# Two orders of matmuls in a streaming encoder step: score pieces of two key maps, and a recurrence with its normaliser as a 129th column

## The edit

Attention: `att_scores` issues the matmuls of both maps alternately, piece by piece of up to 512 keys (first piece of map 0, first of map 1, second of map 0, ...), and both masks behind all pieces. There is one wait for `a_exp` in place of two, for the later of the two exponentials.

Recurrence: the state drops its zero blocks (128 partitions by 4 pairs by 129 columns). The numerator of a head is 64 partitions of `QI` times 129 columns of the state, and its scores times 129 columns of `VC`; the two heads of a pair use the two halves of the array in turn for the first of these. The sums lie in banks 0 and 1 (three heads each) and, for the last pair, in banks 2 and 5, so the wait for `output` of the chunk before (`c_y`), which reads bank 5, moves from the contribution to the last pair of the numerator. The contribution is one matmul a head of 64 weight columns, with its output on the lower or upper 64 partitions. ScalarE's `chunk_out` has four copies for the numerator and four small ones for the normaliser, whose column VectorE copied before; the denominator waits for these. The update is one fused multiply-add a pair out of PSUM, in place of a decay and four adds. The transposed gate rows move within bank 2, `turn_out` and `turn_in` wait for the new counts, and the memsets and the state's loads and stores follow the new shape. The diff, cut to its core:

```diff
-            CB = sb("CB", [P, NPAIR, 2, DV + 1], F32, sc)
-            CS = sb("CS", [P, NPAIR, 2, DV + 1], F32, sc)
+            CB = sb("CB", [P, NPAIR, DV + 1], F32, sc)
+            CS = sb("CS", [P, NPAIR, DV + 1], F32, sc)
...
+            def summed(self, h, w=DV + 1):
+                o = (h // 2 if h < 6 else 0) * (DV + 1)
+                return PS[self.f, h % 2 if h < 6 else 2 + 3 * (h % 2), o:o + w]
...
-                pe.wait_ge(sem("c_hn"), 2 * C.n + 2)
-                pe.wait_ge(sem("c_qn"), C.n + 1)
+                pe.wait_ge(sem("c_hn"), 4 * C.n + 4)
+                pe.wait_ge(sem("c_qn"), 4 * C.n + 4)
...
-                pe.transpose(PS[C.f, 2, 0:H], RC[:, 0, C.f], ident[0:H, 0:H])
-                pe.transpose(PS[C.f, 2, H:2 * H], RC[:, 1, C.f], ident[0:H, 0:H]).then_inc(sem("c_turned"), 1)
+                pe.transpose(PS[C.f, 2, 496:496 + H], RC[:, 0, C.f], ident[0:H, 0:H])
+                pe.transpose(PS[C.f, 2, 496 + H:512], RC[:, 1, C.f], ident[0:H, 0:H]).then_inc(sem("c_turned"), 1)
...
-                    b, o = p // 2, 256 * (p % 2)
-                    pe.matmul(PS[C.f, b, o:o + 256], QI[:, p, C.f], S[:, p, :, 0:DV], start=True, stop=False,
-                              skip_group_check=True)
-                    pe.matmul(PS[C.f, 2, 2 * p:2 * p + 2], QI[:, p, C.f], S[:, p, :, DV], start=True, stop=False,
-                              skip_group_check=True)
+                    if p == NPAIR - 1:
+                        pe.wait_ge(sem("c_y"), C.n + 2)
+                    for a in range(2):
+                        r = slice(64 * a, 64 * a + 64)
+                        pe.matmul(C.summed(2 * p + a), QI[r, p, C.f], S[r, p, :], start=True, stop=False,
+                                  skip_group_check=True)
+                    for a in range(2):
+                        mm = pe.matmul(C.summed(2 * p + a), SD[C.f, 2 * p + a, C.f], VC[C.f, 2 * p + a, :],
+                                       start=False, stop=True, skip_group_check=True)
+                mm.then_inc(sem("c_num"), 1)
+
+            def contribution(C):
+
+                pe.wait_ge(sem("c_kw"), C.n + 1)
+                for p in range(NPAIR):
                     for a in range(2):
                         h = 2 * p + a
-                        pe.matmul(PS[C.f, b, o + a * P:o + a * P + P], SD[C.f, h, C.f], VC[C.f, h, 0:DV],
-                                  start=False, stop=True, skip_group_check=True)
-                        mm = pe.matmul(PS[C.f, 2, h:h + 1], SD[C.f, h, C.f], VC[C.f, h, DV:DV + 1],
-                                       start=False, stop=True, skip_group_check=True)
-                mm.then_inc(sem("c_num"), 1)
-
-            def contribution(C):
-
-                pe.wait_ge(sem("c_y"), C.n + 2)
-                pe.wait_ge(sem("c_kw"), C.n + 1)
-                for p in range(NPAIR):
-                    k = KN[C.f, p * P:p * P + P]
-                    pe.matmul(PS[:, 3 + p // 2, 256 * (p % 2):256 * (p % 2) + 256], k, VC[C.f, 2 * p:2 * p + 2, 0:DV],
-                              start=True, stop=True)
-                    mm = pe.matmul(PS[:, 5, p:p + 1], k, VC[C.f, 2 * p, DV:DV + 1], start=True, stop=True)
+                        mm = pe.matmul(PS[64 * a:64 * a + 64, 3 + p // 3, (p % 3) * (DV + 1):(p % 3 + 1) * (DV + 1)],
+                                       KN[C.f, h * DK:(h + 1) * DK], VC[C.f, h, :], start=True, stop=True,
...
             def turn_out(C, last=False):
 
+                pe.wait_ge(sem("c_qn"), 4 * C.n + 8)
                 if last:
-                    pe.wait_ge(sem("c_upd"), 5 * C.n + 10)
+                    pe.wait_ge(sem("c_upd"), 4 * C.n + 8)
...
-                for m in range(2):
-                    r = slice(64 * m, 64 * m + 64)
-                    back = 1 if t.i in (0, 4, 5, 6, 7, 8) else 2
-                    if not (first and t.i < back and t.hp == 0):
-                        pe.wait_ge(sem("a_exp"), 2 * t.n + (m + 1 - 2 * back))
-                    if t.i == 0 and m == 0:
-                        pe.wait_ge(bank_free, 3 * t.h + (RING + G_Q + 3))
-                        pe.wait_ge(sem(f"k_in{t.hp}"), 16 * t.h + (32 - 16 * t.hp))
-                    if t.sample:
-                        if m == 0:
-                            pe.wait_ge(sem("kc_in"), t.h + 1)
-                        pe.sem_inc(sem("sample_step"), 1)
-                    q = QQ[r, t.hp, t.q0:t.q0 + t.L]
-                    for c in range(0, t.keys, 512):
-                        w = min(512, t.keys - c)
-                        masked = not t.sample and c + w == t.keys
-                        mm = pe.matmul(PS[t.f, t.bank(m, c), 0:w], q, KK[r, t.hp, t.k0 + c:t.k0 + c + w],
-                                       start=True, stop=not masked, skip_group_check=True)
-                        if masked:
-                            mm = pe.matmul(PS[t.f, t.bank(m, c), w - P:w], MA[r, :], MB[r, :], start=False, stop=True,
-                                           skip_group_check=True)
-                    mm.then_inc(sem("a_scores"), 1)
+                back = 1 if t.i in (0, 4, 5, 6, 7, 8) else 2
+                if not (first and t.i < back and t.hp == 0):
+                    pe.wait_ge(sem("a_exp"), 2 * t.n + (2 - 2 * back))
+                if t.i == 0:
+                    pe.wait_ge(bank_free, 3 * t.h + (RING + G_Q + 3))
+                    pe.wait_ge(sem(f"k_in{t.hp}"), 16 * t.h + (32 - 16 * t.hp))
+                if t.sample:
+                    pe.wait_ge(sem("kc_in"), t.h + 1)
+                    pe.sem_inc(sem("sample_step"), 1)
+                for c in range(0, t.keys, 512):
+                    w = min(512, t.keys - c)
+                    for m in range(2):
+                        r = slice(64 * m, 64 * m + 64)
+                        mm = pe.matmul(PS[t.f, t.bank(m, c), 0:w], QQ[r, t.hp, t.q0:t.q0 + t.L],
+                                       KK[r, t.hp, t.k0 + c:t.k0 + c + w], start=True,
+                                       stop=t.sample or c + w < t.keys, skip_group_check=True)
+                        if t.sample and c + w == t.keys:
+                            mm.then_inc(sem("a_scores"), 1)
+                if not t.sample:
+                    w = t.keys - (t.keys - 1) // 512 * 512
+                    for m in range(2):
+                        r = slice(64 * m, 64 * m + 64)
+                        pe.matmul(PS[t.f, t.bank(m, t.keys - 1), w - P:w], MA[r, :], MB[r, :], start=False, stop=True,
+                                  skip_group_check=True).then_inc(sem("a_scores"), 1)
 
             def att_turn(t):
 
...
-                for b in range(2):
-                    act.activation(HN[C.f, 4 * b:4 * b + 4, :], PS[C.f, b, :].rearrange("p (h e) -> p h e", h=4), ACT.Copy)\
-                        .then_inc(sem("c_hn"), 1)
-                act.wait_ge(sem("c_hn"), 2 * C.n + 4)
+                for a in range(2):
+                    act.activation(HN[C.f, a:6:2, :], PS[C.f, a, 0:3 * (DV + 1)].rearrange("p (h e) -> p h e", h=3)[:, :, 0:DV],
+                                   ACT.Copy).then_inc(sem("c_hn"), 1)
+                for a in range(2):
+                    act.activation(HN[C.f, 6 + a, :], PS[C.f, 2 + 3 * a, 0:DV], ACT.Copy).then_inc(sem("c_hn"), 1)
+                for a in range(2):
+                    act.activation(C.number(2)[:, a:6:2], PS[C.f, a, DV:3 * (DV + 1):DV + 1], ACT.Copy)\
+                        .then_inc(sem("c_qn"), 1)
+                for a in range(2):
+                    act.activation(C.number(2)[:, 6 + a:7 + a], PS[C.f, 2 + 3 * a, DV:DV + 1], ACT.Copy).then_inc(sem("c_qn"), 1)
+                act.wait_ge(sem("c_hn"), 4 * C.n + 8)
...
-                dve.wait_ge(sem("c_num"), C.n + 1)
-                dve.tensor_copy(C.number(2), PS[C.f, 2, 0:H]).then_inc(sem("c_qn"), 1)
-                dve.wait_ge(sem("c_qn"), C.n + 2)
+                dve.wait_ge(sem("c_qn"), 4 * C.n + 8)
                 cl(C, 1, dve.scalar_tensor_tensor(C.number(4), C.number(2), -1.0, C.number(2), ALU.mult, ALU.max))
                 cl(C, 2, dve.tensor_tensor(C.number(4), C.number(4), C.number(1), ALU.max))
                 cl(C, 3, dve.reciprocal(C.number(3), C.number(4)))
 
             def update(C):
 
-                S, u0 = C.state, 5 * C.n + 5
-                s3 = S[:, :, :, :].rearrange("p q a b -> p q (a b)")
-                dve.tensor_tensor(s3, s3, DEC4[:, :].unsqueeze(2).to_broadcast([P, NPAIR, 2 * (DV + 1)]), ALU.mult)\
-                    .then_inc(sem("c_upd"), 1)
+                S = C.state
                 dve.wait_ge(sem("c_kv"), C.n + 1)
-                dve.wait_ge(sem("c_upd"), u0 + 1)
-                for a in range(2):
-                    r = slice(64 * a, 64 * a + 64)
-                    out = S[r, :, a, 0:DV].rearrange("p (b q) e -> p b q e", b=2)
-                    new = PS[r, 3:5, :].rearrange("p b (q x e) -> p b q x e", q=2, x=2)[:, :, :, a, :]
```

(15 more changed lines are left out.)

18 lines of the change are left out of this document (8 added, 10 removed).

## The computation

```python
def mlstm_chunk(carry, inp):
    c0, n0, m0 = carry
    ...
    s = jnp.einsum('blhd,bshd->bhls', q, k) * jnp.exp(dmat - m[..., None])
    inter = jnp.exp(a - m)
    num = jnp.einsum('bhls,bshe->bhle', s, v) + inter[..., None] * jnp.einsum('blhd,bhde->bhle', q, c0)
    qn = jnp.sum(s, axis=-1) + inter * jnp.einsum('blhd,bhd->bhl', q, n0)
    h = num / jnp.maximum(jnp.abs(qn), jnp.exp(-m))[..., None]
    ...
    c1 = decay[..., None, None] * c0 + jnp.einsum('bhs,bshd,bshe->bhde', w_last, k, v)
    n1 = decay[..., None] * n0 + jnp.einsum('bhs,bshd->bhd', w_last, k)
...
def diff_attn_core(q, k, v, qpos, kpos, lam):
    s = jnp.einsum('bqhcd,bkhcd->bchqk', q.astype(jnp.float32), k.astype(jnp.float32)) * (HD_B ** -0.5)
    allowed = (kpos[None, :] // CHUNK) <= (qpos[:, None] // CHUNK)
    p = jax.nn.softmax(jnp.where(allowed, s, NEG_INF), axis=-1)
    w = p[:, 0] - lam * p[:, 1]
    return jnp.einsum('bhqk,bkhe->bqhe', w, v.astype(jnp.float32))
```

## Where the time went without the edit

| | before |
|---|---|
| median of 3 runs | 2968.2 us (2967.41 to 2968.56) |
| profiled execution | 2966.61 us |
| its span on the core | 2964.8 us |
| mean granted TensorE clock | 0.958 |
| TensorE busy | 2757.6 us, 93% of the span |
| VectorE, ScalarE, GpSimd busy | 45%, 25%, 11% |
| recurrence, first chunk's numerator to the output projection | 255.60 to 476.93 us |
| attention, six middle heads at a steady pace | 1640 to 1985 us holds most of them |

### Profiler output for the unedited kernel

The page is one execution under the profiler, slowest core; times in us unless marked ns, Lnnn a source line. Parts: engine busy times, 40 slices in busy tenths (PEclk is TensorE's granted clock), DMA queues, the critical chain, the costliest instruction groups (busy, mean ns, idle before and its releaser), DMA issues.

```text
span 2964.8 us, 43654 instructions
## 1 busy us (share of the span) xinstructions
PE 2757.6 (93%) x17165; PEld 2648.4 (89%) x17165; DVE 1338.5 (45%) x2154; ACT 738.3 (25%) x1263; POOL 332.4 (11%) x282
## 2 busy tenths in 40 slices
PE   7998997879999999996899999999879999999995
PEld 6998997879999999996898777768879999999995
DVE  5323666473333333347212566664473333333345
ACT  4112442231111111123112444553231111111121
POOL 0000000151011100112100000000150011100111
PEclk9998997989999999998999999988999999999997
DMA  3324542101111111110332212120101111111111
GB/s 112 98 92 114 120 110 81 43 19 48 48 42 50 42 49 43 44 48 22 101 100 88 70 55 66 43 86 17 42 22 48 45 43 49 42 50 42 47 38 59
DMA packets 251952, 176.35 MB, mean 59 GB/s; under 512 B 14264, under 2 KB 242064, under 8 KB 251872
## 3 DMA queue, kind: packets, MB, share of 16 engines
q1 hardware_dynamic: 171152, 109.57, 12.4%
q10 hardware_dynamic: 80720, 65.69, 7.5%
HBM read 141.05 MB, written 34.12 MB: 59 GB/s over the span
## 4 chain that ended last, share of the span: by engine, by line
PE 75%; issue 14%; DVE 7%; ACT 2%; POOL 1%; SPq 0%; DMA 0%; ACTq 0%; POOLq 0%; DVEq 0%
PE PS L336 22%; PE PS L337 21%; PE PS L338 21%; PE PS L617 4%; DVE X L1510 3%; PE PS L645 2%; DVE XL L1208 1%; PE PS L631 1%; DVE Y L1506 1%; PE PS L389 1%; PE PS L620 1%; PE PS L378 0%; ACT WH L746 0%; DVE WL L1181 0%; POOL MS L1723 0%
## 5 line engine op out<-in xcount | busy, mean ns | idle before, releaser
L336 PE MATMUL PS<-XH,WH 128*128 128x352 f32 x3072 | 1010.5, 329 | 77.0 <-DVE XL L1208 64.0
L337 PE MATMUL PS<-XL,WH 128*128 128x352 f32 x3072 | 993.4, 323 | 0.0
L338 PE MATMUL PS<-XH,WL 128*128 128x352 f32 x3072 | 993.1, 323 | 0.0
L336 PEld LDWEIGHTS PS<-XH,WH 128*128 128x128 f32 x3072 | 584.1, 190 | 86.4 <-issue 48.6
L337 PEld LDWEIGHTS PS<-XL,WH 128*128 128x128 f32 x3072 | 585.0, 190 | 0.0
L338 PEld LDWEIGHTS PS<-XH,WL 128*128 128x128 f32 x3072 | 582.8, 190 | 0.0
L336 PE MATMUL PS<-HH,WH 128*128 128x352 f32 x1536 | 500.2, 326 | 4.8 <-DVE WL L1181 4.8
L338 PE MATMUL PS<-HH,WL 128*128 128x352 f32 x1536 | 499.0, 325 | 0.0
L337 PE MATMUL PS<-HL,WH 128*128 128x352 f32 x1536 | 496.7, 323 | 0.0
L746 ACT ACTIVATE WH<-WR 128x1024 fp32r<-128x1024 f32 x192 | 202.3, 1054 | 773.2 <-PE PS L338 588.6
L1563 DVE TENSOR_TENSOR Y<-Y,PS 128x352 f32<-128x352 f32 x384 | 199.7, 520 | 397.2 <-PE PS L338 396.2
(11 more groups left out here) (221 smaller groups left out, 2196.6 us busy)
## 6 DMA issues: line engine op xcount, KB each, us to landing
WR<-in_w_up SPq DMA_DIRECT2D x64, 512.0 KB, 4.0
WR<-in_w_down SPq DMA_DIRECT2D x64, 512.0 KB, 3.5
proj_s<-STG ACTq DMA_DIRECT2D x24, 528.0 KB, 2.7
WR<-in_w_in_a SPq DMA_DIRECT2D x24, 512.0 KB, 3.8
CH<-proj_s ACTq DMA_DIRECT2D x8, 1024.0 KB, 11.8
WR<-in_w_kv SPq DMA_DIRECT2D x16, 512.0 KB, 3.9
out<-OT ACTq DMA_DIRECT2D x16, 512.0 KB, 3.3
OG<-proj_s ACTq DMA_DIRECT2D x8, 528.0 KB, 4.2
```

Of the source, the lines that this page charges most:

```text
L336: pe.matmul(out, lh, rh, start=start, stop=False)
L337: pe.matmul(out, lh, rl, start=False, stop=False)
L338: return pe.matmul(out, ll, rh, start=False, stop=stop)
```

## On the chip

The kernel now needs 1.5% less time.

| | before | after |
|---|---|---|
| median of 3 runs | 2968.2 us | 2923.6 us (2918.2 to 2929.1) |
| ratio | | 0.985 (95% interval 0.9836 to 0.9864) |
| profiled execution (its span) | 2966.6 us (2964.8) | 2918.2 us (2916.4) |
| mean granted clock | 0.958 | 0.961 |
| recurrence: first chunk | 33.59 us | 24.68 us |

The forecast was 2934, its own range 2922 to 2947. The kernel is 1.5% faster, by 44.6 us in the medians and 48.4 in the profiled executions: 16.2 in the recurrence, 29.7 in attention, and 2.5 in stages that the change doesn't touch (in a second profiled execution of after these were 3.5 slower than in before, so they are scatter). The stretches of after (columns as in rows 1): four chunk steps, the sample chunk, a steady attention head and the last head.

A forecast was written before the change was run, and what follows sets the result against it. TensorE's matmul order bounds attention; in middle chunks, loads just hidden behind TensorE bind next. Attention -25.5, middle chunks +3.2, first chunk -6.8, last and sample -4.7 sum to -33.8 us: 2934, own range 2922 to 2947, with rivals 2908 to 2950.

The forecast's parts named there:

- Scores: Attention: both maps side by side save 0.95 us in each of tiles 4 to 7, net 3.4 a head.
- rival 2: Attention: matmuls start strictly in order, tile 7 takes about 2.6 us, attention gains 14, total 2945; chance 0.10.
- rival 3: Attention: maps overlap no more than already shown, no gain, 0.25 us a head lost, total 2962; chance 0.07.
- the joint wait: Attention: both maps wait for the second exponential, costing 0.2 us after tile 6, 0.3 after tile 7, 0.1 after tile 3.
- First and last head: Attention: other waits rule in these two heads, so each gains 2.6 us.
- Numerator and contribution: Recurrence chunk: numerator falls from 6.11 to 4.1 us, contribution from 2.62 to 1.1; TensorE loses 3.5 a chunk.
- Middle chunks: Six recurrence chunks: waits for exponents (2.6 us pause) and, harder, query weights leave 1.5 us gain together; +3.2 with the clock.
- rival 1: Middle chunks are bound by TensorE after all and gain 6 x 3.5 = 21 us, total 2910; chance 0.16.
- Clock in the middle chunks: Second filler after the pause: clock falls to half in four or five of six chunks, +4.7 us, bounds 0 and 9.
- rival 4: Middle chunks: clock stays low after the pause until the next numerator, some 12 us a chunk, total 3003; chance 0.07.
- First, last and sample chunk: Recurrence ends: first chunk -6.8 us, last chunk with the sample chunk -4.7, from shorter numerators and earlier updates.
- ScalarE's copies: Middle chunks: copies ahead of the denominator take 2.4 us; update ends 8.7 us in, before exponents at 9.6, cover 0.9.

The follow-up runs named there:

- e_lastb: Kernel before with three matmuls whose results nobody reads added in each of tiles 2 to 7 of the last head: 2958.2 us, ratio 0.9967.
- e_qi: Kernel after with the 1 MB load of the chunk after next issued behind the query weights' load instead of ahead: 2921.8 us, ratio 0.9845.
- e_dt: Kernel after with a chunk's decay exponents loaded one step earlier: 2902.9 us, ratio 0.9779.
- e_rec: Kernel after with the score order of before, so the recurrence change alone: 2957.9 us, ratio to before 0.9961.
- e_split: Kernel after with a separate exponential wait for each map again in the prompt tiles: 2923.3 us in one execution.
- e_masks: Kernel after with each mask right behind its own map's last piece instead of both behind all pieces: 2922.1 us in one execution.
- e_lasta: Kernel after with three matmuls whose results nobody reads added in each of tiles 2 to 7 of the last head: 2920.3 us, ratio 0.9842.
- e_both: Kernel after with the exponents loaded one step early and the 1 MB load issued behind the query weights: 2902.2 us, ratio 0.9778.
- e_best: Kernel after with early exponents, the numerator's 64-row matmuls first (start flag once per bank) and unread matmuls in the last head: 2895.9 us, ratio 0.9755.
- e_group: Kernel after with the numerator's eight 64-row matmuls issued first and its eight full-height ones behind: 2920.2 us in one execution.

## Looking back

### Why the prediction was right, and where its sizes were off

The measured time lies 10 us below the forecast and inside its range, near the lower end; the mechanism is the one given. By its steps:

- **Scores.** Tile 7 forecast 2.15 us, measured 2.14; a steady head 3.4 less forecast, 3.36 measured. Strictly ordered starts (2.6 us, rival 2) and no overlap (rival 3) are ruled out by that tile. That the net figure fits so well is partly luck, since two terms in it were off against each other: the joint wait costs 0.13 us in the prompt tiles and 0.25 ahead of the sample tile, together 0.4 and not 0.6, and some 0.4 in place of the 0.1 allowed is lost in the steps behind the scores.
- **First and last head.** 2.6 each forecast; the first gave 2.8, the last 7.9, by the clock (see `e_lastb`). The six heads between gave 19.1 and not 20.4: two of them took 45.6 us in after, one 48.9 in before. So attention gave 29.7 in place of 25.5, and the excess is the last head's.
- **Numerator and contribution.** 4.1 and 1.1 forecast, 4.26 and 1.03 measured; the contribution's halves do run abreast. The Trainium skill's rule that a change of tiling mode drains TensorE ("TensorEngine Tiling (Array Packing)", Key Properties) agrees with the trace in that a change costs time, now measured at 0.20 us each; a full 0.3 us tail is too much.
- **Middle chunks.** Right in kind: the pause is there (forecast 2.6 us, 2.1 to 3.7 measured), TensorE's 3.2 us less of work gives nothing, rival 1 (2910) fails. One step was in the wrong order: the forecast held the query weights for the harder bound and the exponents for the lesser; `e_qi` and `e_dt` show the reverse.
- **Clock in the middle chunks.** Forecast to fall in four or five of six; in seven profiles with a pause of 1.8 to 3.7 us (after twice, `e_rec`, `e_qi`, `e_split`, `e_masks`, `e_lasta`) it fell in 19 chunks of 42, between one and five of six, and in none of twelve chunks with a pause of up to 1.05 us (`e_dt`, `e_both`). The length of the pause did not decide it: the clock fell after 1.8 us (`e_qi`) and held after 3.4 (`e_lasta`). A fall lengthens that filler from 4.0 to between 5.4 and 6.8 us. One of the forecast's own signs of being wrong came up in places, a clock under 0.9 over a whole chunk: 0.87 once in the second profile of after and in `e_split`, twice in `e_rec`. It cost 1.0 to 1.2 us more than the other falls, far from the 12 us a chunk of rival 4, whose low clock until the next numerator no profile of a middle chunk shows. Forecast +3.2 us for the six; -0.2 and +3.2 in the two profiles of after, +6.5 in `e_rec`.
- **First, last and sample chunk.** 11.5 forecast, 16.0 measured. The first chunk gave 8.9 instead of 6.8 (24.7 us here, up to 25.5 in other profiles with this numerator): numerator and contribution took 8.98 us and not 10.4, since the clock recovered while the contribution ran, and the first filler, partly at half clock in before, took 1.0 less. The last chunk gave 2.9 and not 2.4, by two misses of opposite sign: VectorE's chain behind the denominator, where 0.4 stood for the update, lost 2.5 us, and the copies ahead of it, for which nothing stood, cost 1.4; the numerator gave 1.8 of the 2.0. The contribution counts there only through the 0.55 us that VectorE waited for it. The sample chunk gave 4.1 and not 2.3: its numerator at half clock 2.5 and not 1.4, its update 1.7 (1.5), and the small copies took 0.2 in place of 0.6.
- **ScalarE's copies** cost nothing in the middle chunks of after, as the cover of 0.9 us said: VectorE still waited for the exponents in all six. Where the cover is missing they do cost: 1.4 us in the last chunk, and in `e_best`, with the table load, they set the pause.

### What to carry to other kernels

A full engine in a profile does not show what is only just hidden behind it: look for the load or the chain that lands next, and count the shortened work against that. A pause that replaces work can cost more than it saves, because the clock may fall in it; `e_group` made TensorE's work 7 us shorter and the chunks no shorter. Issuing one load a step earlier was worth 21 us, more than the whole change had gained in that stage.

### What the runs showed of the hardware

- Matmuls of 64 weight columns by 129 run abreast in the two column halves: sixteen passes in 1.03 us, as for the two row halves, where sixteen passes of the full array take 282.12 - 280.14 = 1.98 (`e_group`).
- A change between half and full array costs 0.20 us on average of both directions, measured as 1.18 us for six (`e_group` against after).
- A start flag acts on the whole bank: the numerator of `e_group` lost addends of earlier sums, which moved the results by up to a relative 0.61, and that of `e_best`, where only the bank's first sum carries the flag, kept them. This agrees with the Trainium skill ("PSUM — Partial Sum Buffer", The four PSUM rules): of two sums open at once in a bank, the second start flag clears the marks of the first, whose next matmul then overwrites instead of adding.
- ScalarE's load of a function table took 1.28 us, and it sits in the chain of the middle chunks where it stands ahead of the copies (`e_best`).
- The clock does not simply follow the busy share that a profile shows: 0.50 for 25.4 us in before's last head with TensorE 94% busy, but a mean of 0.93 over the last 29.83 us of after's, in which TensorE was busy for 23.61.
